# The down projection of tiles 2 to 6 placed in the next tile's recurrence, in a two-layer hybrid decoder kernel

## The chip, the cores and the metric

One Trainium2 chip, one program on its 8 cores. Each core computes two of the 16 sequences and exchanges nothing with the others. The metric is the device time of the slowest core, in microseconds. Engines: TensorE (PE), VectorE (DVE), ScalarE (ACT), GpSimd (POOL) and SyncE (SP); in this kernel the last two mostly start DMAs.

## The reference

Input x is (16, 2048, 1024); everything below is per token unless it says otherwise.

```
# layer 0 (even)
h = rmsnorm(x, mix_norm[0])
q, f, i, g, u, v = split(h @ w_in_even)              # 512 columns each
f = lb + (1 - lb) * sigmoid(f);  k = 1 - f
# HGRN2, 4 heads, chunks of 64 tokens, state S 128x128 per head
b = cumsum(log f) in the chunk
o = (q exp(b)) S + causal(q exp(b) . k exp(-b)) i;  S = exp(b_last) S + (k exp(b_last - b))' i
a_out = rmsnorm(o, gnorm) * silu(g)
# spatial gating, 4 groups, chunks of 128 tokens
b_out = gelu(u) * (causal(w_s) @ layernorm(gelu(v)) + b_s)
x = x + concat(a_out, b_out) @ w_out_even
h = rmsnorm(x, ffn_norm[0])
x = x + (silu(h @ gate) * (h @ up)) @ down           # d_ff 2816
# layer 1 (odd): the same frame round another mixer
#   Conformer convolution (GLU, causal depthwise width 31, layernorm, swish) beside
#   latent attention (low-rank q and kv, shared rotary key), then w_out_odd and a SwiGLU FFN
x = rmsnorm(x, final_norm)
```

## The kernel before

**Tiles and slots.** A core's 4096 tokens are eight tiles of 512. Tiles 0 to 7 are their pass through layer 0, tiles 8 to 15 the same tokens in layer 1. Features stand on the partitions, the 512 tokens in the free dimension, so one matmul is 128x128 by 128x512. The program is a list of steps, written by `slot_steps(s)`: slot s holds the mixer of tile s and the output projection and FFN of tile p = s-1. All five engines walk the same list, each doing its own part of a step in order, and they meet at semaphores. So the list sets the order of every engine's queue. A step is `(name, tile, index)`.

**Steps of layer 0.** `Pf`, `Pi`, `Pg`, `Pq`, `Pv`, `Pu` (0 to 3 each) are the projections, eight matmuls of 512 columns a step (f, i, g, q, v, u of the reference); ScalarE evacuates each with its function, and `Pq` also needs the exponentials of the recurrence. `Ln`, `Sc`, `Ed`, `Eb`: ScalarE's logarithms, VectorE's four scans (the cumulative sums), chunk edges and centring, ScalarE's exponentials. `kp`: VectorE's decayed k. `kt`: transposes of it. `sp` (0 to 3): scores and state updates of 128 tokens; VectorE masks and carries the state, ScalarE copies it out. `po`: the outputs of the recurrence, evacuated twice by ScalarE (copy and square); `pn`: sums of squares on TensorE; `gn`: ScalarE's rstd (Ln, Exp), VectorE's four normalizing products and four products with the gate. `vs`, `vn`: layernorm of v on VectorE (`vs` partly on GpSimd); `z`: the spatial gating's matmuls.

**Steps of every tile.** `y` (0 to 7): output projection, VectorE adds it to the residual `xr`. `sq`, `sa`, `nd`, `ns`, `nh`: a norm (ScalarE's squares; VectorE's running sum; its split into two bf16 parts; TensorE's sum over partitions with ScalarE's Ln and Exp; VectorE's eight normalized rows, into `sb_hTF` for the FFN and `sb_hTm` for a mixer). `F` (0 to 21): chunk of the FFN, eight gate matmuls and eight up matmuls; ScalarE's Silu of the gate into `sb_gb`, VectorE's product into `sb_act`. `D` (q 0 to 3, kg 0 to 2, c 0 or 1): a down step, 8, 8 or 6 matmuls; behind kg 2 VectorE adds the bank to `xr`. `st`: GpSimd stores two rows of the residual to DRAM. `xy`, `xl`: GpSimd loads two rows of the next tile's residual (into `sb_xr`) or of the tile after's input (into `sb_xn`); an `xy` of tile p waits for the store of the same rows of tile p-1.

**Steps of layer 1.** `ga`, `ge`, `cv`, `cs`, `cd`, `l2`, `l3`: gates, convolution and its norm. `cq`, `ck`, `kr`: low-rank projections; `nn`: sums of squares for their norms; `lq`: VectorE's normalized low-rank rows; `uq`, `ur`, `kn`, `vt`: queries, keys, values. `rt`: VectorE's rotary angles and ScalarE's two sines of them (the sine and cosine tables). Then 22 chunks and attention (`S`, `V`) with the down steps among it.

**Banks.** `F` and `D` use PSUM banks 0 to 3 (chunk ch takes gate and up bank 2(ch mod 2) and the next); everything else goes round a ring of banks 4 to 7.

**Weights.** All come from DRAM in blocks of 512 KB or 384 KB: a `sb_wM` ring of five for the mixer and the output projection, a `sb_wF` ring of five for the FFN (a block is two chunks' gate or up columns, or one (q, kg) of the down projection). When a block's last step is over, SP issues the load of the block five further on. The kernel casts float32 weights to bf16 in DRAM itself; layer 1's 57 blocks are cast by GpSimd, one behind each odd chunk of tiles 2 to 7 (`cast_next`).

**Order in the slots before.** Slots 0 and 1 fill and are irregular. Slots 3 to 7:

```
Pf  Ln  y 0,1  Sc  y 2..5  Ed  y 6,7  Pi  Pg 0,1  ns  Eb  Pg 2,3  nh  Pq and F by turns
kp  F F  kt  Pv and F  vs  (sp, F) x4  vn  Pu 0,1  po  Pu 2,3  pn  F  gn  F  z  the other F,
with the norm of the next tile among them  D x24
```

Slot 2 has the down steps of tile 0 (15 of them) behind each step of `Pf`, `Pi`, `Pg`, `Pq`, then `Pv`, `kt`, the `sp` steps with `Pu` and `y` between, the norm, `vn`, `nh`, two chunks, `po`, a chunk, `pn`, and its own 24 down steps at its end. In chunk 0 the gate's matmul c waits for normalized row c; the up matmuls follow, then chunk 1.

**Lines.** All TensorE matmuls are issued in one line, L964. VectorE's products and adds are L1591, the normalized rows L1599, scans L1721. ScalarE's activations are L1328.

Of the kernel before, what the change touches and what calls it, by code (L numbers as in the profile page):

```python
# [15 lines left out]
D = 1024  # L16
# [98 lines left out]

def first_down():
    steps = with_ends(0, down_steps(0))
    return steps[:10], steps[10:]


def slot_steps(s):
# [84 lines left out]
    if s == 0:  # L206
# [41 lines left out]
        add("pn", 0, 1, 2, 3)  # L248
        add("gn", 0)
# [3 lines left out]
    if s == 1:  # L253
# [31 lines left out]
        F(1)  # L285
        add("gn", 0)
# [21 lines left out]
    if s == 2:  # L308
        _, down = first_down()

        def with_down(name, *ks):
            for k in ks:
                add(name, k)
                while down:
                    out.append(down.pop(0))
                    if not (down and down[0][0] == "st"):
                        break
# [5 lines left out]
        with_down("Pg", 0, 1, 2, 3)  # L323
        add("Ed", 0)
        add("Eb", 0)
        with_down("Pq", 0, 1, 2, 3)
        out += down
        out += load_y(p) + [("xl", 3, q) for q in range(4)]
        add("kp", 0)
        add("Pv", 0, 1, 2, 3)  # L330
        add("kt", 0, 1)
        add("sp", 0)
        add("vs", 0)
        add("Pu", 0, 1)
        add("sp", 1)
        add("Pu", 2)
        add("sp", 2)
        y(*range(4))
        add("sp", 3)
        y(*range(4, NC))  # L340
        end_y()
        add("Pu", 3)
        nF("ns")
        add("vn", 0)
        nF("nh", *range(NC))
        F(2)
        add("po", 0, 1, 2, 3)
        F(1)
        add("pn", 0, 1, 2, 3)
        F(1)  # L350
        add("gn", 0)
        F(1)
# [12 lines left out]
        F(NCH)  # L365
        return out + with_ends(p, down_steps(p))
    if s < NT:
        out += load_y(p)
        if nxt:
            out += [("xl", s + 1, q) for q in range(4)]  # L370
        add("Pf", 0, 1, 2, 3)
        add("Ln", 0)
        y(0, 1)
        add("Sc", 0)
        y(*range(2, 6))
        add("Ed", 0)
        y(6, 7)
        add("Pi", 0)
        end_y()
        add("Pi", 1, 2, 3)  # L380
        add("Pg", 0, 1)
        nF("ns")
        add("Eb", 0)
        add("Pg", 2, 3)
        nF("nh", *range(NC))
        add("Pq", 0, 1)
        F(1)
        add("Pq", 2, 3)
        F(1)
        add("kp", 0)  # L390
        F(2)
        add("kt", 0, 1)
        add("Pv", 0, 1)
        F(1)
        add("Pv", 2, 3)
        F(1)
        add("vs", 0)
        for k in range(4):
            add("sp", k)
            F(1)  # L400
        add("vn", 0)
        add("Pu", 0, 1)
        add("po", 0, 1, 2, 3)
        add("Pu", 2, 3)
        add("pn", 0, 1, 2, 3)
        F(1)
        add("gn", 0)
        F(1)
        add("z", 0, 1)
        F(1)  # L410
        add("z", 2, 3)
        next_stats()
        F(1)
        nm("nd")
        F(1)
        nm("ns")
        F(1)
        for c in range(0, NC, 2):
            nm("nh", c, c + 1)
            F(1)  # L420
        F(NCH)
        return out + with_ends(p, down_steps(p))
    j = s % NTILE
    scales = final_scales(p - 1) if p - 1 >= NT else load_y(p)
# [14 lines left out]
    if s == NT:  # L439
        add("rt", 0)  # L440
    add("cq", 0, 1, 2)
    add("ck", 0, 1)
    add("kr", 0)
    y(0, 1)
    add("nn", 0)
    y(2, 3)
    add("lq", 0)
    y(*range(4, 8))
    add("uq", 0, 1)
    end_y()  # L450
    add("uq", 2, 3)
# [192 lines left out]
def build_program():  # L644
# [20 lines left out]
    with es:  # L665
# [296 lines left out]
        def pe_program(pe):  # L962
# [29 lines left out]

            def gate_up(p, ch):
                for k, nm in enumerate(("g", "u")):
# [4 lines left out]
                    fm(u, blk, ch % 2 * 128, hTF if p else hTm, ready=norm_no["F", p] if ch == 0 and k == 0 else None).then_inc(u.fsem, 1)  # L999
# [63 lines left out]

            def project_tokens_by_half(what, b):
# [12 lines left out]
            def layer0(s, what, k):  # L1077
                if s == 0 and what == "Pf":
                    if k % 2 == 0:
                        project_unscaled(what, k, k // 2)  # L1080
                elif s == 0 and what in ("Pi", "Pv"):
# [6 lines left out]
                elif what == "Pg":  # L1088
                    project(s, what, k, 4 + k // 2, k % 2 * 128, s == 0 and k == 0)
# [227 lines left out]
        def act_program(act):  # L1317
# [56 lines left out]
            def layer0(s, what, k):  # L1374
# [80 lines left out]
                elif what == "gn":  # L1455
# [8 lines left out]
            def layer1(s, what, k):  # L1464
# [13 lines left out]
                elif what == "rt":  # L1478
# [101 lines left out]
        def dve_program(dve):  # L1580
# [112 lines left out]
            def layer0(s, what, k):  # L1693
# [635 lines left out]
```

## Time and profile before

| what | value |
| --- | --- |
| runs, slowest core | 3166.28, 3372.87, 3425.37 us (median 3372.87) |
| profiled execution, its own time | 3173.85 us |
| span of its profile | 3172.3 us (core 0; the others 3152.3 to 3170.6) |
| mean TensorE clock, cores 0 to 3 and 4 to 7 (medians) | 0.982 and 0.992 of full |
| TensorE matmuls | 15833, busy 3074.9 us (97%) |
| VectorE | busy 1662.2 us (52%) |
| ScalarE | busy 1332.1 us (42%) |
| GpSimd | busy 327.2 us (10%) |
| bytes moved by DMA | 603.89 MB, mean 190 GB/s |

Busy time of TensorE is a modelled figure, so 97% doesn't say how much is to be had; for that the stretches have to be read one by one. L followed by a number is a line of the kernel. A row of a timeline is: start, duration, engine, line, operation, output <- input, shapes, count, and in brackets the idle time before it with what ended it. A row of waits is: engine and tile <- what it waited for, us in total, times, longest. The slots of core 0 stand at these times: slot 2 from 257.21 to 480.01, slot 3 to 665.83, slot 4 to 849.88, slots 5 to 7 to 1401.89. They were found by laying the matmuls of the trace in order against the list of steps.

### The profile page before, as it was taken

To read this page: it belongs to the slowest core of one execution; us is meant where nothing else is said; L and a number is where in the kernel's file an instruction comes from. 1 tells how busy PE (TensorE), PEld (TensorE's weight loads), DVE (VectorE), ACT (ScalarE), POOL (GpSimd) and SP (SyncE) were. 2 spreads that over 40 slices of the span, in tenths; PEclk is the share of its full clock that TensorE was granted. 3 is DMA by queue.
4 is the path that set the end of the run, shared out by engine and by line. 5 is a ranking of instruction groups with operands and counts; after the bars stand their busy time and mean duration, and the time that the engine had idled before them with its cause. 6 is when DMAs were issued, how large, how long until landed. Compare 5 with 4: busy or idle time off the path is not lost.

```text
span 3172.3 us, 49862 instructions; the slowest of 8 cores (3152.3 to 3172.3 us)
## 1 busy us (share of the span) xinstructions
PE 3074.9 (97%) x15833; PEld 1408.7 (44%) x15833; DVE 1662.2 (52%) x2582; ACT 1332.1 (42%) x1951; POOL 327.2 (10%) x576
## 2 busy tenths in 40 slices
PE   7999899999999999999999999999999999999998
PEld 3444344444444444444444444443444544445343
DVE  6663625646364564635454655646646365463543
ACT  6643415435252543524343444444434344442521
POOL 1110100000100000010111100110111101111000
PEclk9999999999999999999999999999999999999999
DMA  9889776876867787797575573662757638466234
GB/s 200 183 173 221 221 213 205 191 234 176 234 189 199 208 186 232 192 230 226 172 230 179 166 227 116 227 196 78 252 168 233 194 121 272 128 199 202 68 113 159
DMA packets 169048, 603.89 MB, mean 190 GB/s; under 512 B 22704, under 2 KB 22960, under 8 KB 167984
## 3 DMA queue, kind: packets, MB, share of 16 engines
q1 hardware_dynamic: 123120, 432.90, 43.1%
q0 software_dynamic: 45680, 167.81, 23.0%
q8 instruction: 140, 2.29, 0.3%
q14 instruction: 108, 0.88, 0.1%
HBM read 589.61 MB, written 88.34 MB: 214 GB/s over the span
## 4 chain that ended last, share of the span: by engine, by line
PE 77%; DVE 8%; issue 5%; ACT 4%; DMA 4%; DVEq 0%; POOL 0%; SPq 0%; ACTq 0%; POOLq 0%
PE ps L964 77%; DVE sb_arena L1591 3%; DMA wffnb<-sb_wF 2%; ACT sb_arena L1328 2%; ACT L1328 1%; DVE sb_ssum L1591 1%; DMA sb_xr<-x 1%; DMA sb_wM<-wmix 1%; ACT sb_sq L1328 1%; DVE sb_hTF L1599 1%; DVE sb_arena L1599 1%; DMA sb_xr<-mid 1%; DVE sb_act L1591 0%; DMA sb_wF<-wffnb 0%; ACT sb_rst L1328 0%
## 5 line engine op out<-in xcount | busy, mean ns | idle before, releaser
L964 PE MATMUL ps<-sb_hTF,sb_wF 128*128 128x512 bf16 x5296 | 1173.1, 380 | 17.4 <-ACT sb_gb L1328 8.0
L964 PEld LDWEIGHTS ps<-sb_hTF,sb_wF 128*128 128x128 bf16 x5296 | 511.6, 98 | 640.6 <-issue 47.1
L964 PE MATMUL ps<-sb_act,sb_wF 128*128 128x512 bf16 x2816 | 639.9, 381 | 7.4 <-DMA sb_wF<-wffn 5.2
L1591 DVE TENSOR_TENSOR sb_act<-sb_gb,ps 128x512 bf16<-128x512 bf16 x352 | 240.8, 686 | 577.6 <-PE ps L964 407.0
L1328 ACT ACTIVATE sb_arena<-ps 128x512 bf16<-128x512 f32 (+6 forms) x560 | 378.0, 711 | 359.2 <-PE ps L964 335.3
L964 PE MATMUL ps<-sb_hTm,sb_wM 128*128 128x512 bf16 x1904 | 434.9, 385 | 10.3 <-ACT sb_arena L1328 6.0
L1591 DVE TENSOR_TENSOR sb_arena<-sb_arena 128x512 f32<-128x512 f32 (+11 forms) x430 | 359.2, 852 | 133.8 <-ACT sb_arena L1328 104.7
L964 PEld LDWEIGHTS ps<-sb_act,sb_wF 128*128 128x128 bf16 x2816 | 267.1, 98 | 337.6 <-issue 36.9
L1328 ACT ACTIVATE sb_gb<-ps 128x512 bf16<-128x512 f32 x352 | 206.9, 595 | 485.3 <-PE ps L964 479.5
L1328 ACT ACT_TABLE_LOAD x159 | 204.0, 1283 | 373.4 <-PE ps L964 348.4
L1591 DVE TENSOR_TENSOR sb_xr<-ps,sb_xr 128x512 f32<-128x512 f32 x240 | 163.1, 687 | 322.8 <-PE ps L964 304.4
L964 PEld LDWEIGHTS ps<-sb_hTm,sb_wM 128*128 128x128 bf16 x1904 | 186.9, 99 | 244.3 <-issue 46.1
L964 PE MATMUL ps<-sb_arena 128*128 128x128 bf16 (+7 forms) x1808 | 242.5, 285 | 8.7 <-ACT sb_arena L1328 4.5
L964 PE MATMUL ps<-sb_mixT,sb_wM 128*128 128x512 bf16 x1008 | 239.4, 401 | 2.9 <-DVE sb_mixT L1591 2.3
L1591 DVE TENSOR_TENSOR sb_ssum<-sb_ssum,sb_sq 128x512 f32<-128x512 f32 x240 | 164.9, 687 | 53.5 <-ACT sb_sq L1328 46.4
L1328 ACT ACTIVATE sb_arena<-sb_arena 128x512 f32<-128x512 f32 (+4 forms) x212 | 144.9, 715 | 99.7 <-DVE sb_arena L1591 92.0
L1328 ACT ACTIVATE sb_sq<-sb_xr 128x512 f32<-128x512 f32 x184 | 112.3, 626 | 171.0 <-DVE sb_ssum L1591 104.6
L964 PEld LDWEIGHTS ps<-sb_arena 128*128 128x128 bf16 (+1 forms) x1808 | 114.2, 96 | 150.7 <-issue 80.8
L964 PEld LDWEIGHTS ps<-sb_mixT,sb_wM 128*128 128x128 bf16 x1008 | 102.4, 102 | 135.0 <-issue 55.5
L1591 DVE TENSOR_TENSOR sb_arena<-ps,sb_arena 128x512 bf16<-128x512 f32 (+2 forms) x108 | 84.0, 801 | 130.9 <-PE ps L964 79.0
L964 PE MATMUL ps<-sb_arena,sb_wM 128*128 128x128 bf16 (+1 forms) x1408 | 132.2, 250 | 3.5 <-DVE sb_arena L1591 3.2
L2095 POOL DMA_DIRECT2D sb_hTm<-sb_arena x128 | 69.5, 552 | 566.3 <-DVE sb_arena L1591 564.5
(119 smaller groups left out, 1841.0 us busy)
## 6 DMA issues: line engine op xcount, KB each, us to landing
sb_wF<-wffnb SPq DMA_DIRECT2D x439, 512.0 KB, 4.5
sb_wM<-wmixb SPq DMA_DIRECT2D x268, 512.0 KB, 6.1
sb_wF<-wffnb SPq DMA_DIRECT2D x60, 384.0 KB, 3.6
sb_xn<-mid POOLq DMA_DIRECT2D x36, 512.0 KB, 16.1
mid<-sb_xr POOLq DMA_DIRECT2D x32, 512.0 KB, 6.0
sb_wF<-wffn POOLq DMA_DIRECT2D x31, 512.0 KB, 8.3
wffnb<-wffn POOLq DMA_DIRECT2D x30, 512.0 KB, 7.9
sb_xn<-x POOLq DMA_DIRECT2D x28, 512.0 KB, 17.2
```

The source lines that it names most:

```text
L964: return pe.matmul(out, lhsT=lhsT, rhs=rhs, start=st, stop=sp, skip_group_check=True)
L1328: return act.activation(out=out, in_=in_, func=func, **kw)
L1591: return dve.tensor_tensor(out=out, in0=in0, in1=in1, op=op)
L1599: return dve.scalar_tensor_tensor(out=out, in0=in0, scalar=scalar, in1=in1, op0=op0, op1=op1)
L2095: pool.dma_start(out=czT[32 * a:32 * a + 32, :, f, :], in_=cvz[32 * f:32 * f + 32, a::4, :]).then_inc(conv_out, 16)
```

## The change

Layer 0, slots 2 to 7, now have one order. The down steps of tile p-1 (in slot 2: what is left of tile 0's), which ended the slot before, stand in this one: four among `Pf`, four among `Pi`, and in slots 3 to 7 four among `Pv`, two behind each `sp`, two behind `po`, two behind `gr`. In slot 2 there are 15: four, four, none at `Pv`, one behind each of the first three `sp`, two behind the fourth, one behind `po`, one behind `gr`. Each store is followed by the residual load of the pair of rows before it. `Pg`, `y`, `Pu` and the FFN's norm follow, and then all 22 chunks in a row with `z` and the next tile's norm among them. `gn` is split: `gr` is rstd and the four normalizing products, `gn` the four products with the gate, which comes from `Pg`. The last down steps of tile 6 stay at the end of slot 7.

In all slots from 1 on chunks 0 and 1 of an FFN run together on TensorE (`first_gates_and_ups`): for each normalized row c, the matmuls of two gates and two ups, on all four banks, after both weight blocks. In slot 0 `Pg` does the same with its four steps (`first_gates`). In layer 1 `nn` stands before `y`, `lq` before `y` 2 to 7, all of `uq` behind the end of `y` and its squares, and ScalarE's sines (`rs`) stand apart from `rt`, one step of the convolution later. Arithmetic, weight blocks, casts and matmuls are the same in kind and number.

```diff
+def down_and_loads(p):
+    out = []
+    for st in with_ends(p, down_steps(p)):
+        out.append(st)
+        if st[0] == "st":
+            out += [("xy", p + 1, q) for q in ((st[2] - 1,) if st[2] else ())]
+    return out + [("xy", p + 1, NC // 2 - 1)]
...
-    if s == 2:
...
+    if s < NT:
+        down = first_down()[1] if s == 2 else down_and_loads(p - 1)
+        def D(n):
+            while n and down:
+                n -= down[0][0] == "D"
+                out.append(down.pop(0))
+            while down and down[0][0] != "D":
+                out.append(down.pop(0))
         def with_down(name, *ks):
             for k in ks:
                 add(name, k)
+                D(1)
         with_down("Pf", 0, 1, 2, 3)
         add("Ln", 0)
         with_down("Pi", 0, 1, 2, 3)
         add("Sc", 0)
         add("Ed", 0)
         add("Eb", 0)
+        add("Pq", 0, 1, 2, 3)
         add("kp", 0)
+        (add if s == 2 else with_down)("Pv", 0, 1, 2, 3)
+        add("vs", 0)
         add("kt", 0, 1)
+        for k in range(4):
+            add("sp", k)
+            D((1 if s == 2 else 2) if k < 3 else 2)
+        add("po", 0, 1, 2, 3)
+        D(1 if s == 2 else 2)
+        add("pn", 0, 1, 2, 3)
+        add("gr", 0)
+        D(NCH)
+        out += [("xl", s + 1, q) for q in range(4)]
+        add("vn", 0)
+        add("Pg", 0, 1, 2, 3)
+        y(*range(NC))
+        end_y()
+        add("Pu", 0, 1)
+        add("gn", 0)
         nF("ns")
+        add("Pu", 2, 3)
         nF("nh", *range(NC))
         F(2)
         add("z", 0, 1)
         F(1)
         add("z", 2, 3)
...
         F(NCH)
+        return out + (down_and_loads(p) if s == NT - 1 else [])
...
+            def first_gates_and_ups(p):
+                both = [[U[p, nm, ch] for ch in range(2)] for nm in ("g", "u")]
+                blocks = [fw(p, b) for b in range(2)]
+                for (_, ready), us in zip(blocks, both):
+                    for u in us:
+                        free(u)
+                    pe.wait_ge(*ready)
+                hT = hTF if p else hTm
+                for c in range(8):
+                    pe.wait_ge(*normed.at(norm_no["F", p], c))
+                    for (blk, _), us in zip(blocks, both):
+                        for j, u in enumerate(us):
+                            i = mm(u.ps, blk[:, c * 256 + j * 128:c * 256 + j * 128 + 128], hT[:, c, :], c == 0, c == 7)
+                            if c == 7:
+                                i.then_inc(u.fsem, 1)
...
+    add("nn", 0)
     y(0, 1)
-    add("nn", 0)
-    y(2, 3)
     add("lq", 0)
-    y(*range(4, 8))
-    add("uq", 0, 1)
+    y(*range(2, 8))
     end_y()
-    add("uq", 2, 3)
+    add("uq", 0, 1, 2, 3)
     add("ur", 0)
```

## Rows read from the trace of the kernel before

**Rows 1.** The page: span, and the chain's shares by engine.
```profile
span 3172.3 us, 49862 instructions; the slowest of 8 cores (3152.3 to 3172.3 us)
...
PE 77%; DVE 8%; issue 5%; ACT 4%; DMA 4%; DVEq 0%; POOL 0%; SPq 0%; ACTq 0%; POOLq 0%
```

**Rows 2.** Windows of slots 2 and 4 on core 0, with the columns.
```profile
core 0: us, PE busy (x) PEld busy (x) DVE busy (x) ACT busy (x) POOL busy (x), PEclk, DMA share, GB/s
257.21:480.01 222.80, 209.73 (x1030) 95.05 (x1028) 98.90 (x165) 74.64 (x111) 18.02 (x30) 0.96 0.79 216
...
665.83:849.88 184.05, 181.10 (x921) 83.25 (x920) 94.97 (x160) 79.19 (x115) 15.32 (x25) 0.99 0.74 205
```

**Rows 3.** The same view, core 5, slots 4 and 10.
```profile
660.29:841.97 181.68, 178.78 (x922) 82.64 (x920) 95.09 (x160) 78.87 (x115) 15.34 (x25) 1.00 0.75 207
...
1770.66:1977.26 206.60, 203.88 (x1085) 93.53 (x1084) 116.69 (x165) 91.52 (x133) 23.80 (x44) 1.00 0.58 181
```

**Rows 4.** Timeline of TensorE in tile 3's down steps.
```profile
811.89 38.15 PE L964 MATMUL ps<-sb_act,sb_wF 128*128 128x512 bf16 x176
```

**Rows 5.** Waits of TensorE in slot 2: us in total, times, longest.
```profile
PE ps L964 <- DVE sb_hTF L1599: 4.7, 1, 4.7
PE ps L964 <- ACT sb_arena L1328: 3.7, 4, 2.5
```

**Rows 6.** Waits of TensorE in slots 3 to 7.
```profile
PE ps L964 <- ACT sb_gb L1328: 4.6, 10, 0.5
...
PE ps L964 <- DMA sb_wF<-wffnb: 1.6, 1, 1.6
```

**Rows 7.** Timeline of slot 3: VectorE at sp(2) and sp(3), ScalarE's last state copy.
```profile
565.26 0.68 DVE L1591 TENSOR_TENSOR sb_arena<-ps,sb_consts 128x512 bf16<-128x512 f32 x1
...
569.58 0.68 DVE L1591 TENSOR_TENSOR sb_arena<-ps,sb_consts 128x512 bf16<-128x512 f32 x1
...
571.82 0.63 ACT L1328 ACTIVATE sb_arena<-sb_arena 128x512 bf16<-128x512 f32 x1 [2.03 <-DVE sb_arena L1591]
```

**Rows 8.** Timeline of slot 2: scan, edges, exponentials, vn, normalized rows.
```profile
285.47 4.56 DVE L1721 TENSOR_TENSOR_SCAN sb_arena<-sb_arena 128x512 f32<-128x512 f32 x4
...
290.63 2.90 DVE L1591 TENSOR_TENSOR sb_arena<-sb_arena 128x32 f32<-128x32 f32 x6
...
298.42 3.93 ACT L1328 ACTIVATE sb_arena<-sb_arena 128x32 f32<-128x32 f32 x4
...
351.07 4.19 DVE L1596 TENSOR_SCALAR sb_arena<-sb_arena 128x128 bf16<-128x128 f32 x16
...
355.18 5.38 DVE L1599 SCALAR_TENSOR_TENSOR sb_hTF<-sb_xr,sb_cols,sb_rst 128x512 bf16<-128x512 f32 x8
```

**Rows 9.** Timeline of ScalarE in slot 3: a table load and its gate.
```profile
583.38 1.28 ACT L1328 ACT_TABLE_LOAD   x1 [2.51 <-PE ps L964]
584.67 0.60 ACT L1328 ACTIVATE sb_gb<-ps 128x512 bf16<-128x512 f32 x1
```

**Rows 10.** GpSimd's last residual load of tile 2, and sb_xr's landings there.
```profile
488.39 0.53 POOL L2067 DMA_DIRECT2D sb_xr<-x  x1 [4.79 <-DMA mid<-sb_xr]
...
DMA to landing us min/median/max: 6.3/12.5/15.1
```

**Rows 11.** Landings of weight loads into sb_wF, 788 to 795, then 809 to 816.
```profile
DMA to landing us min/median/max: 5.4/5.7/5.9
...
DMA to landing us min/median/max: 7.9/10.6/12.5
```

**Rows 12.** Windows: y and Pi of slot 4, the norm of slot 2.
```profile
666.00:700.00 34.00, 34.00 (x148) 14.88 (x147) 20.16 (x33) 17.07 (x25) 4.72 (x9) 0.93 0.85 280
...
352.00:364.00 12.00, 7.39 (x18) 2.09 (x19) 8.56 (x21) 3.96 (x5) 0.00 (x0) 0.57 0.25 101
```

**Rows 13.** Timeline of slot 10, core 5: lq on VectorE, a sine.
```profile
1805.29 3.09 DVE L1591 TENSOR_TENSOR sb_arena<-sb_arena 128x512 bf16<-128x512 bf16 x5
...
1842.25 0.72 ACT L1328 ACTIVATE sb_arena<-sb_arena,sb_cols 128x512 f32<-128x512 f32 x1 [4.66 <-DVE sb_arena L1591]
```

More of the change, by code:

```diff
@@ L285, in slot_steps @@
         F(1)
+        add("gr", 0)
         add("gn", 0)
@@ L313, in with_down @@
                 add(name, k)
[L314 to L317, printed above, removed]
+                D(1)
         with_down("Pf", 0, 1, 2, 3)
@@ L322, in slot_steps @@
         add("Sc", 0)
-        with_down("Pg", 0, 1, 2, 3)
         add("Ed", 0)
         add("Eb", 0)
-        with_down("Pq", 0, 1, 2, 3)
-        out += down
-        out += load_y(p) + [("xl", 3, q) for q in range(4)]
+        add("Pq", 0, 1, 2, 3)
         add("kp", 0)
-        add("Pv", 0, 1, 2, 3)
+        (add if s == 2 else with_down)("Pv", 0, 1, 2, 3)
+        add("vs", 0)
         add("kt", 0, 1)
-        add("sp", 0)
-        add("vs", 0)
-        add("Pu", 0, 1)
[L335 to L342, printed above, removed]
+        for k in range(4):
[4 more added lines that the diff above has]
+        add("pn", 0, 1, 2, 3)
+        add("gr", 0)
+        D(NCH)
[4 more added lines that the diff above has]
+        end_y()
+        add("Pu", 0, 1)
+        add("gn", 0)
         nF("ns")
-        add("vn", 0)
+        add("Pu", 2, 3)
         nF("nh", *range(NC))
         F(2)
[L347 to L352, printed above, removed]
         add("z", 0, 1)
@@ L365, in slot_steps @@
         F(NCH)
[L366 to L422, printed above, removed]
+        return out + (down_and_loads(p) if s == NT - 1 else [])
     j = s % NTILE
-    scales = final_scales(p - 1) if p - 1 >= NT else load_y(p)
+    scales = final_scales(p - 1) if p - 1 >= NT else load_y(p) if s > NT else []
     if s == NT:
@@ L440, in slot_steps @@
         add("rt", 0)
+        add("rs", 0)
     add("cq", 0, 1, 2)
@@ L466, in slot_steps @@
             out.append(("rt", s + 1, 0))
+        if k == 2 and nxt:
+            out.append(("rs", s + 1, 0))
         add("cv", k)
@@ L1062, in project_unscaled, with first_gates @@
                             i.then_inc(u.fsem, 1)
+            def first_gates():
+                us = [U[0, "Pg", k] for k in range(4)]
+                blocks = [mw(0, 4 + k) for k in range(2)]
+                for u in us:
+                    free(u)
+                for _, ready in blocks:
+                    pe.wait_ge(*ready)
+                for c in range(8):
+                    pe.wait_ge(*normed.at(norm_no["m", 0], c))
+                    for k, u in enumerate(us):
+                        i = mm(u.ps, blocks[k // 2][0][:, c * 256 + k % 2 * 128:c * 256 + k % 2 * 128 + 128], hTm[:, c, :], c == 0, c == 7)
+                        if c == 7:
+                            i.then_inc(u.fsem, 1)
             def project_tokens_by_half(what, b):
@@ L1080, in layer0 @@
                         project_unscaled(what, k, k // 2)
+                elif s == 0 and what == "Pg":
+                    if k == 0:
+                        first_gates()
                 elif s == 0 and what in ("Pi", "Pv"):
@@ L1088, in layer0 @@
                 elif what == "Pg":
-                    project(s, what, k, 4 + k // 2, k % 2 * 128, s == 0 and k == 0)
+                    project(s, what, k, 4 + k // 2, k % 2 * 128)
                 elif what == "Pq":
@@ L1774, in layer0 @@
                         tt(F1[:, h, :], F1[:, h, :], F2[:, h, :], ALU.mult).then_inc(omul.sem, 1)
+                elif what == "gn":
                     for h in range(4):
```

15 lines of the change are left out of this document (9 added, 6 removed).

## The prediction

> **What bounds the kernel now.** I read the page first: TensorE ends the chain in 77% of a span of 3172.3 us [rows 1]. Then the windows of single slots on core 0, and of the same slots on core 5 [rows 2, 3]. A dense run gives the floor: 176 matmuls of 512 columns from 811.89 to 849.88 are 0.216 us each [rows 4], so a step of eight is 1.73 us and one of six 1.30. In matmuls of 512 columns slot 2 has 928, slots 3 to 7 have 820 each, slot 10 has 933 (counted from the step lists). Floor against window: slot 2 200.3 against 222.80, slot 4 177.0 against 184.05 (181.68 on core 5), slot 10 201.4 against 206.60 on core 5 [rows 2, 3]. So little is to be had: 22.5 us in slot 2, some 4.7 us a slot of real waiting in slots 3 to 7 (the other 2.4 on core 0 are a lower clock: 0.93 over 666 to 700 [rows 12]), 5.2 us in slot 10. Who is waited for stands in the waits of TensorE: in slot 2 the normalized rows, once for 4.7, and ScalarE's copies [rows 5]; in slots 3 to 7 ScalarE's gate outputs, 4.6 us in ten waits, no single one over 0.5 except a weight DMA of 1.6 [rows 6].
>
> Of three runs the median is 3372.87 us, the lowest 3166.28. The profiled execution took 3173.85; the sum is made against it, 6% below the median, and the forecast is a time of that kind. About 2% (63 us) is what a measurement can tell from no change.
>
> **The recurrence filled with down steps (slots 3 to 7).** No instruction is added: 24 down steps (38.0 us) leave the slot's end and stand four among Pf, four among Pi, four among Pv, twelve from sp(0) on. The 22 chunks that were the filler run at the end. I follow TensorE from the slot's start S by 1.73 and 1.30 us. Pq is reached at S+26.8. VectorE scans after the second add of q=0 (S+20.8): four scans 4.6, edges and centring 3.1, then ScalarE's exponentials 1.8 and 1.8, so the first Pq multiply stands at S+30.4 and Pv at S+33.7 doesn't wait (the lengths are those of slot 2 [rows 8]). Pv now ends right before kt, as it does in slot 2, where TensorE waited for ScalarE's copies up to 2.5 us [rows 5]; here a down step follows each Pv and I take 0.5, bounds 0 and 2.5.
>
> VectorE needs 4.32 us per sp with one gate product in it [rows 7], so 3.7 without. From S+49.0: 4.4, 3.7, 3.7, two down adds 1.3, and sp(3) begins at S+62.1; the last copied state comes 2.9 us after that [rows 7], at S+65.0. TensorE gets to po at S+63.6: a wait of 1.5 us, bounds 0 and 3. Before, a chunk and Pu 0,1 covered it. The two down steps behind po (3.5 us) and ScalarE's eight evacuations (4.4) leave pn free.
>
> **Residual and norm.** The adds of the last two down steps stand behind gr's products on VectorE and end at S+78.4. GpSimd's queue then holds the store, two residual loads and four loads of xn in order. The last residual pair is issued 6.9 us after its store (three loads of 1.57 and 4.79 idle between them, up to 488.39 [rows 10], and the store's 0.53), at S+85.3. y(6) is complete at S+92.9. At 9.4 us, midway between the least landing (6.3) and the median (12.5), this pair lands at S+95, at the ends 6.3 and 15.1 [rows 10] at S+92 or S+100: a cost of 0 to 7 us behind a cover of two Pu steps; I take 0.5. Of the two ends it is nearer the early one, because here two loads stand in the queue, not four.
>
> The norm's chain (add, square, split sums, Ln, Exp: 7.9 us behind y(7)) has four Pu steps, 6.9, beside it: 1.0 lost. vn, which stood in the middle of that chain in slot 2 (351.07, 4.19 us), is gone from it.
>
> **Chunks 0 and 1 together.** The combined form lets matmuls follow the normalized rows c by c: 0.86 us a row against VectorE's 5.38 for eight, 0.67 [rows 8]. But all four banks fill at the end. Chunk 2 then waits for the first Silu: table load 1.28 and Silu 0.60 behind the first gate's last matmul [rows 9], with an allowance of 0.54 for the two semaphores, less the three matmuls behind it (0.65): 1.8 us in layer 1, 1.3 in layer 0 where z(0), z(1) stand between. This is paid in slots 8 to 16 too, where before F waited for nothing. If the load were hidden it would be 0.5; two further table switches make it 3. The load is followed by its Silu within 0.02 us [rows 9]. The Trainium skill (ScalarE: Activation LUTs, What ACT_TABLE_LOAD costs) puts a switch at 2.66 us, with a drain of 1.38 beside the load; by that each such stall would be 1.4 us longer, some 20 us in all. The row doesn't show the drain where the engine was idle before.
>
> Slots 3 to 7 then wait 0.5+1.5+0.5+1.0+1.3 = 4.8 us, against 4.7 now: nothing gained. What was filler for the recurrence has been exchanged for other filler of the same length.
>
> **Weight loads in the chunk run.** Each odd chunk of tiles 3 to 7 also issues one cast of layer 1's weights, 11 a slot. Five wF buffers give a gate block 13.8 us from its issue to its use, an up block 10.4. In slot 4's present run of dense chunks the latest landing grows from 5.9 (788 to 795) to 12.5 us (809 to 816) [rows 11], with five casts beside it. Now 22 chunks stand in a row, with all eleven. At a growth of 0.8 us per pair of chunks the 13.8 are reached in the last two or three pairs: 1 us a slot, 5 in all; bounds 0 and 5 a slot. In slot 3 one such wait of 1.6 exists already [rows 6] and isn't new. Slots 3 to 7: +0.5+5-1.5 = +4.
>
> **Slot 2.** Its down steps thin out as well. The scan still starts behind D(0,2,2,0)'s add at 285.5 and ends with the exponentials of 298.4 to 302.4, 4 us earlier now as ScalarE has no Pg between [rows 8]; but Pq has nothing between its steps, so Pv waits 4.4. kt and sp(0) wait 4 for Pv's evacuation, po 5.9 (one down step per sp, 2.4 us, against 3.7 of VectorE), pn 1.5, then 1.0 and 1.3 as above, residual 2, and 2 for a lower clock: 22 us. Less the present 4.7 and its like: 752 matmuls at the floor are 162.3, plus 22 is 184.3, against 222.8-38.0 = 184.8 now. Zero; bounds -6 and +7. The half clock after a wait costs in both: 0.57 over 352 to 364 [rows 12].
>
> **Layer 1.** nn and lq move ahead, so the y adds no longer queue behind lq's 3.09 us, and y(7)'s square stands ahead of uq's copies: ns and the kn banks come 1.5 to 2.5 us earlier [rows 13]. The sine tables no longer hold ScalarE before cv(1), where it idled 4.66 us [rows 13]: 0.6 of TensorE. Against that 1.8, less 0.2 that F loses now: -0.3 to -1.3 a slot, I take -0.7. Eight slots -6, slot 16 +1.5.
>
> **Slots 0 and 1.** Pg together in slot 0 is followed by a weight block that lands when Pg ends now; in slot 1 kt waits for VectorE's chain, which doesn't begin sooner. Zero, bounds -3 and +1. gr and gn cost nothing: the same eight instructions in two parts.
>
> Sum: 0 (slot 2) +4 -6 +1.5 = -0.5; with a little for slots 0 and 1, -2: 3173.85-2 = 3172 us.
>
> **The rivals.** (a) *The weight queue decides.* If the growth goes on from 12.5 us, the run is bound by DMA from its sixth pair on: five pairs at 1.1 us (up to the 13.8 it is free) make 5.5 a slot, 27 in slots 3 to 7, less the 5 counted: 3194. For it: the growth, and the wait in slot 3. Against: TensorE lost nothing to it in slots 4 to 7. It decides from 13.8 us of landing time. (b) *The waits really vanish.* Fewer gate products on VectorE in the recurrence, po and the residual in time, ns earlier in layer 1 by the full 2.5: -2.5 in each of slots 3 to 7, -6 in slot 2, -1.5 in each layer 1 slot: 3142. For it: VectorE's load per sp falls below TensorE's 4.1; against: po's cover. (c) *The clock.* On core 0 dense stretches do have a lower clock (0.93 over 34 us [rows 12]). If the 80 us of chunks and norm in five slots ran at 0.93, that is 6 us each, 30 in all: 3202. The Trainium skill (TensorE: Matmul & The Clock Gate, Seeing it yourself) says a die drops to 13/16 of the clock once three of its cores run dense matmuls, for as long as they do; by that each of the five stretches would lose 18 us, 92 in all. Slot 4 as a whole averages 0.99 with dense chunks in it [rows 2], so it isn't held here. (d) *Waits of 4 us in slot 2 and po bring more half clock*: 3.4 us at half per wait, 1.7 lost, in seven places: +12, 3184.
>
> **How the numbers follow.** Forecast (sums near zero, 3160 to 3184) 0.55, (a) 0.17, (b) 0.18, (c) 0.03, (d) 0.07. The range leaves out (c) and half of (b) and (a): 3148 to 3196. Only (a) with all eleven pairs bound (12 us a slot, 60 in all) and something beside it passes 2%: slower 0.03, faster 0.01, same 0.96.
>
> **What the changed profile would show.** Right: TensorE waits of 1 to 2 us for ScalarE's gb once per slot from slot 1 on; a wait of about 1.5 at po in slots 3 to 7; slots 3 to 7 within 2 us of 184; layer 1 slots a little shorter. Wrong: weight waits at the end of the chunk runs over 1 us (a), no wait at po (b), PEclk under 0.98 in the chunk runs (c). If y waits for xr, the store behind gr is the step that failed.

## The result: slower by 1.2%

The changed kernel took 3196.64, 3197.93 and 3212.34 us, the kernel before 3165.70 to 3166.92 us: a ratio of 1.0119, with a 95% interval of 1.0092 to 1.0147. The forecast was 3172, with a range up to 3196; the measurement lies just beyond it, and the time moved where no movement was forecast. The interval shows that 1.2% can be told from no change here, though it is less than the 2% that the prediction took as the least. Executions in which one of the two dies (cores 0 to 3 and 4 to 7) ran at a lower clock for much of the time are left out here and below.

The profiled execution took 3197.93 us. The page's head and its chain, which answer to [rows 1]:

```profile
span 3196.4 us, 49808 instructions; the slowest of 8 cores (3181.4 to 3196.4 us)
...
PE 74%; DMA 10%; DVE 7%; issue 5%; ACT 3%; DVEq 0%; POOL 0%; ACTq 0%; SPq 0%; POOLq 0%
```

DMA in the chain has gone from 4% to 10%, TensorE from 77% to 74%. The windows of single slots on core 5, whose clock is not lowered in either kernel, answer to [rows 2, 3]: slots 2, 4, 10 and 16.

```profile
core 5: us, PE busy (x) PEld busy (x) DVE busy (x) ACT busy (x) POOL busy (x), PEclk, DMA share, GB/s
261.20:446.41 185.21, 168.11 (x853) 76.31 (x852) 97.00 (x162) 75.17 (x111) 17.74 (x28) 0.98 0.83 214
637.58:822.76 185.18, 178.43 (x922) 82.58 (x921) 95.64 (x160) 75.27 (x111) 15.33 (x25) 1.00 0.76 202
1805.65:2012.68 207.03, 203.80 (x1084) 93.48 (x1084) 116.69 (x165) 91.49 (x133) 23.82 (x44) 1.00 0.56 181
3033.28:3181.86 148.58, 140.62 (x640) 62.82 (x641) 53.77 (x83) 35.06 (x55) 2.19 (x4) 0.99 0.38 125
```

Slot 4 grew from 181.68 to 185.18 us, slot 10 from 206.60 to 207.03. Slot 16 grew from 144.05 (its window in the kernel before) to 148.58. Slot 2 was 225.83 us on this core and has given up 38.0 us of down steps, which leaves 187.8; it is 185.21.

To add up all slots I use one quantity, the **loss**: the length of a slot less a fixed 0.2133 us for each 512 columns that its matmuls stream (the dense run of [rows 4] shows 0.216, so a slot that never waits still loses some 2 us). It is a mean over the six cores whose records of matmuls are complete (0, 1, 3, 5, 6 and 7). In the profile of the kernel before, cores 0 to 3 have a granted clock of 0.982 and cores 5 to 7 one of 0.991 to 0.994, where the changed kernel has 0.991 or more on all; so the row of the kernel before over six cores is some 5 us too high, and the change is read from the two rows of cores 5 to 7 alone. The number in brackets is that of the experiment.

| kernel | slot 0 | 1 | 2 | 3 to 7 | 8 to 15 | 16 | all |
| --- | --- | --- | --- | --- | --- | --- | --- |
| before | 18.8 | 22.5 | 26.2 | 43.9 | 71.0 | 8.2 | 190.7 |
| changed | 19.9 | 26.5 | 25.4 | 60.8 | 72.9 | 12.7 | 218.1 |
| before, cores 5 to 7 | 18.5 | 22.3 | 26.5 | 40.9 | 69.2 | 7.9 | 185.3 |
| changed, cores 5 to 7 | 19.3 | 26.2 | 26.3 | 61.3 | 71.8 | 12.9 | 217.8 |
| changed, casts spread evenly (1) | 19.7 | 27.2 | 24.5 | 51.0 | 77.1 | 12.5 | 212.0 |
| changed, casts placed (9) | 19.6 | 27.6 | 24.6 | 39.9 | 75.5 | 12.9 | 199.9 |
| before, casts bunched (2) | 19.6 | 20.9 | 25.3 | 135.7 | 78.0 | 8.2 | 287.6 |
| changed, no pair of chunks (3) | 19.2 | 20.8 | 26.9 | 79.8 | 60.2 | 8.2 | 215.0 |
| before, pair of chunks (4) | 18.2 | 27.3 | 24.9 | 39.6 | 80.9 | 12.8 | 203.8 |
| best of the new order (6) | 18.8 | 21.4 | 24.0 | 36.6 | 61.5 | 8.2 | 170.5 |
| before, layer 1's order (7) | 18.8 | 22.0 | 23.9 | 37.4 | 57.0 | 8.2 | 167.3 |
| best of the old order (8) | 19.4 | 22.1 | 23.1 | 38.9 | 58.0 | 8.5 | 169.9 |

So the change costs 32.5 us on cores 5 to 7, about what the slowest core's time went up by (31): 20.4 in slots 3 to 7, 5.0 in slot 16, 3.9 in slot 1, 2.6 in layer 1, 0.8 in slot 0, and 0.2 won in slot 2. Experiments 7 and 8 keep the order of the kernel before in slots 3 to 7 and lose 37.4 and 38.9 there, so in these slots the cost is 20 to 23 us. Slot 0 varies by 3 to 5 us from core to core in every run; I read nothing into it. Slots 8 to 15 differ by up to 5 us between runs of the same steps too (72.9, 77.1 and 75.5 in the changed kernel and experiments 1 and 9), at a granted clock of 0.997 or more; TensorE's waits differ with it, and I have not looked for the reason.

**Slots 3 to 7.** The waits of TensorE there, core 5 (us in total, times, longest), answer to [rows 6]:

```profile
PE ps L921 <- DMA sb_wF<-wffnb: 19.6, 10, 3.0
PE ps L921 <- ACT sb_arena L1323: 8.5, 10, 0.9
PE ps L921 <- ACT sb_gb L1323: 5.9, 5, 1.2
```

The wait for sb_wF was 1.6 us in one wait and is 19.6 in ten. In the timeline of TensorE it stands in the last half of the run of chunks of slot 3 (start, length, matmuls, the idle time before):

```profile
599.02 29.47 PE L921 MATMUL ps<-sb_hTF,sb_wF 128*128 128x512 bf16 x128 [2.45 <-DMA sb_wF<-wffnb]
630.72 7.03 PE L921 MATMUL ps<-sb_hTF,sb_wF 128*128 128x512 bf16 x24 [2.23 <-DMA sb_wF<-wffnb]
```

Between the two waits, 29.47 us of dense matmuls. From the first wait 128 and 24 matmuls are left to the slot's end, 9.5 chunks of 16, and from the second 24, 1.5 chunks: both waits stand in the middle of a chunk, 12 and 20, ahead of its up matmuls. So do all ten of core 5, and 54 of the 56 of over 0.15 us on the six cores, in even chunks from 12 to 20. An up block has 10.4 us from its issue to its use, as the prediction has it, and a gate block 13.8. The up block of chunk 12 was issued at 586.28, and its landing at 598.88 ends the wait:

```profile
L2024 SPq DMA_DIRECT2D sb_wF<-wffnb x1: 320/320/320, 586.3 to 586.3; - x1
...
DMA to landing us min/median/max: 12.6/12.6/12.6
```

The landing times of all weight blocks issued at 565 to 575, at 586 to 596 and at 604 to 607 answer to [rows 11]:

```profile
DMA to landing us min/median/max: 4.2/8.3/10.9
...
DMA to landing us min/median/max: 12.6/13.5/16.5
...
DMA to landing us min/median/max: 5.3/7.2/9.1
```

The median landing grows from 8.3 to 13.5 us. The up blocks alone, one issued every 6.9 us from 565.13 on, landed in 4.2, 6.4, 7.5 and 12.6 us: the last passes its 10.4, TensorE stands, the queue empties, and the next up block is back at 5.3. A wait costs more than its length: in the windows behind the two waits the granted clock is 0.65 and 0.53.

```profile
599.00:603.00 4.00, 3.98 (x13) 1.52 (x14) 1.41 (x3) 0.00 (x0) 0.00 (x0) 0.65 1.39 245
630.72:634.00 3.28, 3.28 (x9) 1.19 (x10) 0.00 (x0) 0.00 (x0) 0.00 (x0) 0.53 1.74 306
```

Chunks 12 and 13 together lose 4.4 us for a wait of 2.45, chunk 20 3.9 for 2.23. On the mean of six cores and five slots chunks 9 to 21 lose 5.15 us a slot; without waits it is 0.53 (experiments 1, 6, 9).

### The profile page after: what moved, and what is told of

It reads as the page before. It is cut to its first block, busy times and chain, and to the rows that moved or that the text cites. A ratio compares the mean times of both kernels' runs of the same rounds, so it can differ in the third digit from the quotient of the medians.

```text
span 3196.4 us, 49808 instructions; the slowest of 8 cores (3181.4 to 3196.4 us)
## 1 busy us (share of the span) xinstructions
PE 3043.3 (95%) x15833; PEld 1399.7 (44%) x15833; DVE 1665.2 (52%) x2582; ACT 1311.5 (41%) x1931; POOL 326.1 (10%) x576
## 3 DMA queue, kind: packets, MB, share of 16 engines
q0 software_dynamic: 45680, 167.81, 23.6%
## 4 chain that ended last, share of the span: by engine, by line
PE 74%; DMA 10%; DVE 7%; issue 5%; ACT 3%; DVEq 0%; POOL 0%; ACTq 0%; SPq 0%; POOLq 0%
PE ps L921 74%; DMA sb_wF<-wffnb 3%; DMA sb_xr<-mid 3%; DVE sb_arena L1586 2%; DVE sb_ssum L1586 1%; DMA wffnb<-sb_wF 1%; DMA sb_xr<-x 1%; ACT sb_arena L1323 1%; DMA sb_wM<-wmix 1%; DVE sb_xn L1594 1%; DMA mid<-sb_xr 1%; ACT L1323 1%; ACT sb_rst L1323 1%; ACT sb_sq L1323 0%; DMA sb_wF<-wffn 0%
## 5 line engine op out<-in xcount | busy, mean ns | idle before, releaser
L921 PE MATMUL ps<-sb_act,sb_wF 128*128 128x512 bf16 x2816 | 651.1, 380 | 7.0 <-DMA sb_wF<-wffn 5.5
L921 PE MATMUL ps<-sb_mixT,sb_wM 128*128 128x512 bf16 x1008 | 220.2, 379 | 2.4 <-DVE sb_mixT L1586 2.3
```

What stands on the lines that cost most here:

```text
L921: return pe.matmul(out, lhsT=lhsT, rhs=rhs, start=st, stop=sp, skip_group_check=True)
```

## The experiments

All runs stand beside runs of the kernel before on the same chip. In the code, lines left out are marked by `...`.

**1. The casts spread evenly.** Only GpSimd's eleven casts of layer 1's weights are moved.

```diff
-                    pool.wait_ge(*used.full)
+                    pool.wait_ge(*used)
...
-                if what == "F" and 2 <= st[1] < NT and st[2] % 2:
-                    cast_next(U[st[1], "u", st[2]])
+                if what == "F" and 2 <= st[1] < NT and st[2] % 4 == 1:
+                    cast_next(U[st[1], "u", st[2]].full)
+                if what == "D" and 1 <= st[1] < NT - 2:
+                    q, kg, c = st[2:]
+                    if (kg, c) == (0, 1):
+                        cast_next(down_done.at(st[1], 2 * q))
+                    if (kg, c) == (NG - 1, 1) and q in (0, 2):
+                        cast_next(U[st[1], "d", q, 1].full)
```

> The changed kernel with layer 1's casts of weights spread over the slot: six behind down steps, five or six behind every fourth chunk, where the changed kernel has eleven behind odd chunks in one run. Nothing else is moved. Theory A (weight loads and casts together ask more of the DMA engines than the run of 22 chunks gives, and the landing time grows until TensorE waits): the loss in the last 13 chunks of slots 3 to 7 falls from 3.7 to 8.9 us a slot to 0.5 to 1.5, in all 20 to 25 us, so 3172 to 3178 us. Rival B (22 chunks in a row are too much for the five wF buffers even without the casts beside them, or the queue of SP is late): the loss stays over 3 us a slot and the time at 3190 or more.

3197.11 us, from a single execution, so no ratio is given: the time did not fall as theory A had it. In the trace both halves can be seen. The waits of slots 3 to 7, core 5:

```profile
PE ps L921 <- DVE sb_sq L1612: 12.8, 5, 4.2
PE ps L921 <- ACT sb_arena L1323: 8.5, 10, 0.9
PE ps L921 <- ACT sb_gb L1323: 5.9, 5, 1.2
```

Not one wait for sb_wF is left, and chunks 9 to 21 lose 0.53 us a slot. But the split of the sum of squares (VectorE, the line that releases `ns`) is now waited for 12.8 us, 4.2 in the worst case. What lies ahead of it is the residual. The residual pairs of slot 4 landed in 4.1 to 6.8 us in the changed kernel and in 7.5 to 14.1 us here (stores and loads of sb_xr issued at 700 to 735, changed kernel first):

```profile
DMA to landing us min/median/max: 4.1/6.5/6.8
```

```profile
DMA to landing us min/median/max: 7.5/9.9/14.1
```

Three casts are issued at 690 to 702 in that trace and land in 10.2 to 16.6 us, in the way of the stores. Loss at Pu and the norm went from 1.8 to 4.4 us a slot. Slots 3 to 7 gained 9.8 in all on the mean core, 23 from the weight waits less 13 at the norm; slots 8 to 15, whose steps are not touched, lose 4.2 more. Theory A holds for the waits, and failed for the sum: over half of it went to the other transfer that the casts meet. Rival B is out.

**9. The casts placed.** The same with four casts behind the down steps of q 0 and 1, and seven behind every third chunk, so that none stands near the last stores.

```diff
-                    pool.wait_ge(*used.full)
+                    pool.wait_ge(*used)
...
-                if what == "F" and 2 <= st[1] < NT and st[2] % 2:
-                    cast_next(U[st[1], "u", st[2]])
+                if what == "F" and 2 <= st[1] < NT and st[2] % 3 == 1:
+                    cast_next(U[st[1], "u", st[2]].full)
+                if what == "D" and 1 <= st[1] < NT - 2 and st[2] < 2:
+                    q, kg, c = st[2:]
+                    if (kg, c) == (0, 1):
+                        cast_next(down_done.at(st[1], 2 * q))
+                    if (kg, c) == (NG - 1, 1):
+                        cast_next(U[st[1], "d", q, 1].full)
```

> The changed kernel with only its casts moved: four a slot behind the down steps of q 0 and 1, seven behind every third chunk. Chunks 0 and 1, slot 0 and layer 1 stay as changed. Theory A: slots 3 to 7 lose 7.1 us each, as in the best version, against 12.2 in the changed kernel: 22 to 26 us in all, and the slowest core comes to 3168 to 3178 us. Rival S (the waits of slots 3 to 7 left the best version because its slots 1 and 8 to 16 were changed too): they still lose over 10 us each, 3190 or more.

3180.80 and 3203.85 us; the two are too far apart for a ratio. The lower lies 3 us above what was expected, so what shows the gain is the profile. In the profile slots 3 to 7 lose 39.9 us against 60.8, a gain of 20.9 where 22 to 26 were expected, and the slowest core of the profiled execution has a span of 3179.2 against 3196.4. Waits of slots 3 to 7, window of slot 4 and landings of the blocks issued at 740 to 835, all of core 5:

```profile
PE ps L921 <- ACT sb_arena L1323: 8.6, 10, 0.9
PE ps L921 <- ACT sb_gb L1323: 5.9, 5, 1.2
PE ps L921 <- DMA sb_wM<-wmixb: 2.9, 1, 2.9
```

```profile
637.21:819.20 181.99, 178.11 (x922) 82.74 (x920) 95.66 (x160) 75.29 (x111) 15.45 (x25) 1.00 0.73 207
```

```profile
DMA to landing us min/median/max: 3.3/5.3/8.1
```

No block lands later than 8.1 us after its issue, under the 10.4 of an up block. Slot 4 takes 181.99 us; in the kernel before it took 181.68 [rows 3]. Rival S is out: slots 3 to 7 lose 8.0 a slot.

**2. The mirror: the order before, its casts bunched** into chunks 13 to 21 and six of the down steps.

```diff
-                    pool.wait_ge(*used.full)
+                    pool.wait_ge(*used)
...
-                if what == "F" and 2 <= st[1] < NT and st[2] % 2:
-                    cast_next(U[st[1], "u", st[2]])
+                if what == "F" and 2 <= st[1] < NT and st[2] % 2 and st[2] > 12:
+                    cast_next(U[st[1], "u", st[2]].full)
+                if what == "D" and 2 <= st[1] < NT - 1:
+                    q, kg, c = st[2:]
+                    if (kg, c) == (0, 1):
+                        cast_next(down_done.at(st[1], 2 * q))
+                    if (kg, c) == (NG - 1, 1) and q in (0, 2):
+                        cast_next(U[st[1], "d", q, 1].full)
```

> The kernel before, in its own order, with the eleven casts of a slot moved together into its last chunks and its down steps (chunks 13 to 21 and six of the down steps), one about each 6.9 us of dense matmuls, where they stood over the whole slot. Theory A: TensorE begins to wait for weight blocks there, 3 to 6 us a slot in slots 3 to 7, 15 to 25 us in all: 3181 to 3191. Rival B (the order of the steps and not the casts makes the waits): no new waits, 3164 to 3170.

3273.23 to 3292.56 us, ratio 1.0329 (1.0288 to 1.0371): 106 us more, where theory A had at most 25. The direction is A's, and rival B is out; the size is not A's. (Unbunched, the eleven casts of slot 4 were issued from 710.3 to 804.9, over 95 us, and not over the whole slot as the expectation says.) The waits of slots 3 to 7, core 5, and the window of slot 4:

```profile
PE ps L964 <- DMA sb_wF<-wffnb: 48.9, 9, 10.9
PE ps L964 <- DVE sb_xr L1591: 18.3, 8, 5.3
```

```profile
677.35:879.88 202.53, 185.40 (x921) 83.84 (x920) 94.98 (x160) 79.08 (x115) 15.63 (x25) 0.96 0.72 186
```

In the run of chunks nothing was lost. All the weight waits stand among the down steps, one of 10.9 us, where the stores and the casts fall together: weight blocks issued at 833 to 846 landed in 18.8 to 22.5 us. Then the residual, which is loaded at the slot's start in this order, comes late behind them (18.3 us at y). I had counted the bytes of chunks and casts, and not the stores and the residual loads of the same 20 us.

**3. The changed kernel, chunks 0 and 1 one behind the other.**

```diff
             def gate_up(p, ch):
-                if ch < 2:
-                    if ch == 0:
-                        first_gates_and_ups(p)
-                    return
...
```

> The changed kernel with chunks 0 and 1 one behind the other again, as before, in all slots; the order of steps stays. Theory P (the four banks filled at once expose the first Silu and its table load, 1.5 us a slot in layer 1, 0.9 more than the old form in slots 2 to 7, 2 to 3 us in slot 1 and 4.5 in slot 16): 22 to 26 us faster than the changed kernel, 3172 to 3176. Rival Q (the time given back there is lost a little later, since the weight queue bounds slots 3 to 7 and other waits follow in layer 1): under 8 us, 3190 or more.

3201.35 to 3207.18 us, ratio to the kernel before 1.0093 (1.0065 to 1.0122): no gain. By slots it is both theories at once. Slot 1 loses 5.7 us less where P had 2 to 3, slots 8 to 15 12.7 less (1.6 a slot) and slot 16 4.5 less, as P had them. But slots 3 to 7 lose 19.0 more. Their waits, core 5, with the window of chunks 0 and 1 in slot 4 (32 matmuls), and the pair in the changed kernel up to chunk 2, z(0), z(1) and the wait behind them included:

```profile
PE ps L921 <- DMA sb_wF<-wffnb: 23.6, 10, 3.4
PE ps L921 <- DVE sb_hTF L1590: 9.1, 31, 0.4
```

```profile
739.52:750.94 11.42, 9.57 (x33) 3.49 (x33) 5.18 (x8) 3.80 (x6) 0.00 (x0) 0.85 0.26 69
```

```profile
740.92:749.62 8.70, 7.52 (x41) 3.60 (x42) 4.51 (x8) 3.45 (x6) 0.51 (x1) 1.00 0.28 90
```

In the new order nothing stands between `nh` and chunk 0, so the gate's matmuls follow VectorE row by row in some six short waits a slot (31 in five slots), and the granted clock is 0.85 over 11.42 us; the pair asks for a row only every four matmuls, waits once for 0.35 us and keeps its clock. Chunks 0 to 2 lose 4.4 us a slot instead of 1.5. The weight waits are still there, 23.6 us on core 5, and chunks 9 to 21 lose 6.2 us a slot instead of 5.15, as rival Q had it.

**4. The kernel before with the pair.**

```diff
+            def first_gates_and_ups(p):
...
             def gate_up(p, ch):
+                if ch < 2:
+                    if ch == 0:
+                        first_gates_and_ups(p)
+                    return
...
```

> The kernel before with only chunks 0 and 1 combined, on four banks, in slots 1 to 16. Theory P: 1.5 us in each of slots 8 to 15, 4.5 in slot 16, 2 to 3 in slot 1, 0 to 1.5 in each of slots 2 to 7: 3184 to 3194. Rival Q (other work lies behind the wait in this order, so most of it costs nothing): 3166 to 3174.

3181.96 to 3193.38 us, ratio 1.0041 (1.0023 to 1.0058). On cores 5 to 7 slot 1 loses 5.5 us more than before, slots 8 to 15 11.7 more (1.5 a slot), slot 16 4.9 more: theory P, but for slot 1. Slots 3 to 7 did not get worse: chunks 0 to 2 lose 0.5 us a slot less than before, as a Pq step stands behind the pair; the rest of the difference there (39.6 against 43.9 on the six cores) is within what runs of one order differ by and the lower clock of the kernel before.

What the pair waits for is not always the Silu. Of the changed kernel, TensorE in slots 1 and 16, with ScalarE's evacuations of the u projections ahead of the pair of slot 1 between:

```profile
144.09 9.78 PE L921 MATMUL ps<-sb_hTm,sb_wF 128*128 128x512 bf16 x32 [4.32 <-DVE sb_hTm L1594]
...
142.16 1.57 ACT L1323 ACTIVATE sb_xn<-ps 128x512 bf16<-128x512 f32 x3
...
3062.41 7.07 PE L921 MATMUL ps<-sb_hTF,sb_wF 128*128 128x512 bf16 x32 [2.58 <-DVE sb_xr L1586]
```

In slot 1 the pair begins at 144.09, 0.4 us behind the end of ScalarE's third Gelu (142.16 + 1.57). That Gelu holds a bank of the four: in slot 1, in both kernels, the projections use banks 0 to 3 too. The row names VectorE's normalized rows instead, but the eight of them begin at 141.02 with 0.67 each, so the first, with which the pair can begin, was done 2.4 us before. The chunk alone waited 2.15 us there. The bank is read from these times and from the kernel; no run moves the Gelus. In slot 16 it waits 2.58 us for VectorE's add of the last held down step; the chunk alone, on the two other banks, followed the down step at once. In slot 4 it is the Silu as forecast, with its table load (ScalarE, then TensorE):

```profile
747.47 1.28 ACT L1323 ACT_TABLE_LOAD   x1 [5.23 <-PE ps L921]
748.77 1.08 ACT L1323 ACTIVATE sb_gb<-ps 128x512 bf16<-128x512 f32 x2
...
749.62 3.61 PE L921 MATMUL ps<-sb_hTF,sb_wF 128*128 128x512 bf16 x16 [1.18 <-ACT sb_gb L1323]
```

The load takes 1.28 us, the first Silu follows in 0.02, and TensorE waits 1.18. The Trainium skill (ScalarE: Activation LUTs, What ACT_TABLE_LOAD costs) adds a drain of 1.38 to a switch. By that the wait would be about 2.6, an estimate (1.18 + 1.38); the trace shows no such drain. Nor is it there where ScalarE was not idle: in slot 1 an ACTIVATE ends at 140.85, the load stands from 140.87 to 142.15, and the first Gelu starts at 142.16.

**7. The kernel before with layer 1's order alone.**

```diff
...
+    add("nn", 0)
     y(0, 1)
-    add("nn", 0)
-    y(2, 3)
     add("lq", 0)
-    y(*range(4, 8))
-    add("uq", 0, 1)
+    y(*range(2, 8))
     end_y()
-    add("uq", 2, 3)
+    add("uq", 0, 1, 2, 3)
...
+        if k == 2 and nxt:
+            out.append(("rs", s + 1, 0))
...
```

> The kernel before with only the changed order of layer 1: nn and lq ahead of y, all of uq behind the squares, the sines one step later. Theory L (the sums of the norm come 1.2 to 1.7 us sooner in each of slots 8 to 15 and nothing else is late): 3152 to 3158 us. Rival (the wait moves to the key and value banks or the convolution): 3163 to 3167.

3152.95 to 3161.29 us, ratio 0.9965 (0.9951 to 0.9979). Slot 10, core 5, against 206.60 [rows 3]:

```profile
1772.66:1977.89 205.23, 203.71 (x1084) 93.54 (x1084) 116.78 (x165) 91.62 (x133) 23.81 (x44) 1.00 0.57 182
```

1.37 us less. The two matmuls of the norm's sum waited 0.80 and 0.42 us in the kernel before and wait for nothing here. On cores 5 to 7 slots 8 to 15 lose 57.3 us against 69.2, 1.5 a slot.

**6 and 8. The best of either order.** Six: the changed kernel with the casts of experiment 9, the pair in slots 2 to 7 alone, slot 0 as before. Eight: the kernel before with layer 1's new order and the pair in slots 2 to 7 alone.

```diff
...
-                if ch < 2:
+                if ch < 2 and 1 <= p < NT - 1:
...
```

> The order of the changed kernel, with four casts a slot behind the first down steps (none near the residual's last stores) and seven behind every third chunk; chunks 0 and 1 combined in slots 2 to 7 alone, one behind the other in slots 1 and 8 to 16; slot 0's Pg as before. Theory A with P: 4 to 5 us less in each of slots 3 to 7 against the changed kernel, 5 in slot 1, 1.7 in each of slots 8 to 15, 4.6 in slot 16, together 45 to 50: 3143 to 3155 us. Rival R (casts among the down steps delay the store and the load of the residual, and the norm's sums come late, by 2 to 5 us a slot as when the casts were spread evenly): 3160 to 3175, with the loss at Pu and the norm over 3 us in slots 3 to 7.

> The kernel before, in its own order of slots 2 to 7 and with its own casts, with the changed order of layer 1 and with chunks 0 and 1 combined in slots 2 to 7 alone. If both small gains hold (1.3 to 1.7 a slot in layer 1, 0.5 in each of slots 3 to 7, up to 3 in slot 2): 3148 to 3155 us. If the combined form costs there what it costs in layer 1: 3158 to 3166.

Six: 3154.10 to 3160.21 us, ratio 0.9967 (0.9954 to 0.9979). Eight: 3150.50 to 3160.12, ratio 0.9962 (0.9949 to 0.9975). Slots 4, 10 and 16 of the first, slot 4 of the second, core 5:

```profile
624.12:806.11 181.99, 178.22 (x922) 82.75 (x920) 95.67 (x160) 75.41 (x111) 15.45 (x25) 1.00 0.76 207
1769.16:1974.90 205.74, 203.93 (x1085) 93.69 (x1084) 116.78 (x165) 91.69 (x133) 23.79 (x44) 1.00 0.58 182
2993.78:3136.15 142.37, 138.62 (x641) 62.53 (x641) 53.86 (x83) 35.24 (x55) 2.19 (x4) 1.00 0.40 131
```

```profile
662.64:844.33 181.69, 178.76 (x921) 82.72 (x920) 94.91 (x160) 78.89 (x115) 15.32 (x25) 1.00 0.74 207
```

Slots 4 of the two orders differ by 0.30 us in 182. Six lost 47.6 us less than the changed kernel on the mean core, inside the 45 to 50 expected; all its times but the lowest were above the 3143 to 3155, as I had taken them from a middle core and not from the slowest. Rival R is out: Pu and the norm lose 1.6 us a slot. Both beat the kernel before by 0.3 to 0.4%, and neither can be told from the other or from experiment 7: what can be measured of the gain is layer 1's order.

**5. The changed kernel again** beside these.

> The changed kernel itself once more, beside the next three on one chip. Both theories: 3196 to 3212 us, with 3.5 to 9 us of loss in the last 13 chunks of each of slots 3 to 7.

3207.47 us. On cores 5 to 7 of its profile slots 3 to 7 lose 58 to 68 us (56 to 65 in the first trace), and chunks 9 to 21 lose 4.1 to 9.3 a slot (2.8 to 8.9).

## Why the prediction was wrong

- **The recurrence filled with down steps.** Right. In slot 4 the changed kernel waits 0.81 at sp(0) (0.5 was taken), 0.90 at po (1.5), and on the mean of cores and slots it loses 1.8 at the residual and the norm (1.5) and 1.4 at the pair (1.3). `po` in slot 3:

```profile
511.45 1.99 PE L921 MATMUL ps<-sb_arena 128*128 128x128 bf16 x48 [0.90 <-ACT sb_arena L1323]
```

With the casts out of the way (experiments 6 and 9) slot 4 is as long as before to 0.3 us, and slots 3 to 7 lose 36.6 and 39.9 where the old order loses 37.4 and 38.9 (7 and 8). That the one filler is worth as much as the other is shown.

- **Weight loads in the chunk run. This step failed,** in its size: 1 us a slot was taken, with bounds of 0 and 5. The loss is 5.15 us a slot against 0.53 without waits, so 4.6 a slot and 23 in all, of which 5 were counted. The mechanism was the one named: the landing time grows until it passes what the five buffers give. Three things went wrong in the sizing. I took a growth of 0.8 us per pair of chunks, but [rows 11] already have the latest landing 6.6 us later after 21 us, three pairs, which is 2.2 a pair; the medians above grow by 1.7. I held it against the 13.8 of a gate block, and TensorE waits for up blocks, whose 10.4 the prediction gives and doesn't use; so the first wait of a slot comes at chunk 14 or 16 in most, where 18 was forecast. And I priced a wait at its length, where one of 2.45 us costs 4.4 by the lower clock behind it, which [rows 12] already showed. Experiments 1, 9 and 6 take the casts away and the waits go with them. Experiment 2 bunches them in the old order and weight waits appear there too, but among the down steps.

- **Layer 1 and slot 16.** The pair was sized rightly for slots 8 to 15: 1.6 a slot was taken, experiments 3 and 4 show 1.4 and 1.5 on cores 5 to 7. The order was over-valued: the forecast of -0.7 needs 2.3 from it, and it gave 1.1 and 1.5 there (experiments 3 and 7). Together they gave +0.3 a slot. Eight slots were put at -6 us and cost 2.6, the second largest miss of the sum. Slot 16 cost 4.5 to 5.0 instead of 1.5: I had counted the Silu and not the fourth bank, which the held down step keeps.

- **Slots 0 and 1.** Forecast at zero or a little below. Slot 1 costs 3.9 us, and the pair accounts for all of it (4.4 and 5.5 on these cores in experiments 3 and 4): banks again, by the times above held by ScalarE's Gelus. I had looked at what `kt` waits for in that slot and not at the chunks ahead of it.

- **Slot 2.** Forecast zero; measured -0.2 on cores 5 to 7. Pv waited 4.7 us in the trace against the 4.4 forecast.

- **Rivals.** (a) is what happened in slots 3 to 7, and its 27 us are near the 23 measured. That is partly luck: it had five pairs bound beyond 13.8 us at 1.1 each, and the trace has one to four waits a slot, nearly all for up blocks beyond 10.4. (b) did not come. (c), the lower clock of dense stretches, did not come: all eight cores of the changed kernel are at 0.991 to 0.994. The window of slot 4, with 22 chunks in a row, has a clock of 1.00. The Trainium skill (TensorE: Matmul & The Clock Gate, Seeing it yourself) would have three or more dense cores of a die at 13/16; here the trace disagrees for the changed kernel. In the kernel before, cores 0 to 3 do have that level, 31 stretches each of 2.4 to 9.2 us, so it comes and goes and isn't held while the cores are dense. One on core 0 near the start of slot 3, in the columns of [rows 2]:

```profile
488.00:497.00 9.00, 9.00 (x36) 3.76 (x35) 5.49 (x7) 5.23 (x7) 2.60 (x5) 0.81 0.94 286
```

(d) did not come where it was put: slot 2 did not get longer, and at po the wait was 0.90 us. Half the clock came behind the weight waits instead, and is part of (a)'s price.

The forecast was -2 us, and the parts on cores 5 to 7 add up to 32.5. Of the 34.5 between them 16.4 lie in slots 3 to 7, 8.6 in layer 1, 6.2 in slots 0 and 1, 3.5 in slot 16 and -0.2 in slot 2. What stays open is the rest between cores: the loss of chunks 9 to 21 ranges from 2.2 to 8.9 us by core and slot, and I have not found what sets them within that.

## What to carry to other kernels

When filler is exchanged, ask which transfers hang on the old filler's steps: here the exchange was worth nothing and the eleven casts that rode on the chunks cost 23 us. In slot 4 of core 5 they were issued from 748.5 to 823.7, over 75 us and one every 7 to 10, where before they took 95 with gaps of 15 and 18 us among them. Hold each load's landing against its own cover: the shortest one, here 10.4 us, decides. Price a wait of TensorE at its length plus the half-speed stretch behind it. And an accumulation that opens four banks at once must be checked against whoever holds the third and the fourth.

## What was not expected of the hardware

- The delay of a queue that is slightly overloaded doesn't settle: in the run of chunks up blocks landed in 4.2, 6.4, 7.5 and 12.6 us, with the DMA engines busy for 0.99 of the stretch (584.32 to 637.58), then TensorE's wait of 2.45 let it fall to 5.3. With one cast to three chunks instead of two it never passed 8.1.
- GpSimd's casts, half of a megabyte written each, slow stores and loads that share the 16 DMA engines: residual transfers took at most 6.8 us, and up to 14.1 with three casts ahead of them (experiment 1).
- With some six waits of at most 0.4 us among the matmuls of chunks 0 and 1 the granted clock was 0.85 over 11.42 us, where with a single wait of 0.35 us ahead of 32 dense matmuls it stayed at 1.00.
